# Expert places cut from 128 to 112, and the rows of each expert turned by VectorE instead of TensorE

### What does this kernel compute?

```python
combine = jnp.sum(jax.nn.one_hot(expert_id, N_EXPERTS) * weights[..., None], axis=1)
h = jax.nn.silu(jnp.einsum('td,edf->tef', xt, w_gate)) * jnp.einsum('td,edf->tef', xt, w_up)
y = jnp.einsum('tef,efd->td', h * combine[:, :, None], w_down)
```

### Which lines change?

Each expert has 112 places; the matmuls for gate and up move 112 columns, and down's output and the store have 112 rows. The load still takes 128 rows (the last 16 belong to the next expert), now as four transfers to 32 partitions each, which put four stretches of 256 features side by side; VectorE's transpose in 32x32 blocks writes `XET` directly, so that TensorE's transposes and the two copies from PSUM are gone. The first expert's rows are picked in turned form by matmuls with the token rows as the stationary side. The loops over experts are unrolled. The slots of the ring are assigned differently (the even experts hold slots 2, 1, 0), and three slabs of the next layer's input projection, not two, are loaded near the end of the expert stage, ahead of the store of the last expert. Four semaphores of the recurrent part are merged into two.

```diff
-C = 128
+C = 112
+XS_ROWS = -(-(SLOTS + P - C) // P) * P
+SETS = [(2, 1, 0), (3, 4, 5)]
...
-        w_outs = [slab(5), W_OUT2, W_OUT3, slab(4)]
+        w_outs = [slab(0), W_OUT2, W_OUT3, slab(1)]
...
+                expert_load(0, 0)
                 for k in range(3):
-                    expert_load(0, k, k)
-                expert_load(1, 3, 0)
+                    expert_load(1, k)
                 sp.wait_ge(y_made, count(l, y_made, TILES))
                 for k in range(1, 3):
-                    expert_load(1, 3 + k, k)
+                    expert_load(0, k)
...
+                def xe_load(first, q, signal):
+                    for i in range(4):
+                        src = xs[first, 256 * i:256 * i + 256].rearrange("(b s) n -> s b n", b=4)
+                        sp.dma_start(v3(XE[32 * i:32 * i + 32, q, :], 4), src).then_inc(signal, 16)
+                def rows_load(e):
+                    xe_load(slice(C * e, C * e + P), e % 2, xe_loaded[e % 2])
+                def ye_store(e):
                     sp.wait_ge(ye_act, count(l, ye_act, e + 1))
                     sp.wait_ge(ye_dve, count(l, ye_dve, e + 1))
+                    sp.dma_start(ys[C * e:C * e + C, :], YE[0:C, e % 2, :]).then_inc(ye_stored[e % 2], 16)
+                sp.wait_ge(scattered, l * (16 * 2 * TILES) + 16 * 2 * TILES)
+                rows_load(1)
+                rows_load(2)
+                for e in range(NE):
+                    if e + 3 < NE:
+                        sp.wait_ge(xet_ready, count(l, xet_ready, e + 1))
+                        rows_load(e + 3)
+                    if e + 2 < NE:
                         sp.wait_ge(gu_made, count(l, gu_made, e + 1))
+                        for k in range(2):
+                            expert_load(e + 2, k)
+                    if e >= 1:
                         sp.wait_ge(dn_made, count(l, dn_made, 2 * e))
+                        if e + 1 < NE:
+                            expert_load(e + 1, 2)
+                        ye_store(e - 1)
+                    if e == 15 and l + 1 < DEPTH:
+                        for n in range(3):
+                            w_in_load(l + 1, n)
+                ye_store(15)
...
+                def turn_rows(q):
+                    return dve.transpose(XET[:, q, :, :].rearrange("p c (b s) -> p c b s", b=4),
+                                         XE[:, q, :].rearrange("p (b f c) -> p c b f", b=4, c=KC))
+                def turn_e(e):
+                    dve.wait_ge(xe_loaded[e % 2], count(l, xe_loaded[e % 2], 64 * ((e + 1) // 2)))
+                    if e >= 2:
+                        dve.wait_ge(gu_made, count(l, gu_made, e - 1))
+                    turn_rows(e % 2).then_inc(xet_ready, 1)
...
+                turn_e(1)
+                h_mul(0)
+                for e in range(1, NE):
+                    if e + 1 < NE:
+                        turn_e(e + 1)
+                    h_mul(e)
+                    ye_copy(e - 1)
+                ye_copy(NE - 1)
...
-                    for half in range(2):
-                        ins = pe.matmul(PS[:, half, :], OH[0:r, p, :], X[0:r, t, 512 * half:512 * half + 512], start=(p == 0), stop=(p == TILES - 1),
-                                        skip_group_check=True)
-                        if p == TILES - 1:
+                    for c in range(KC):
+                        ins = pe.matmul(PS[:, c // 4, C * (c % 4):C * (c % 4) + C], X[0:r, t, c::KC], OH[0:r, p, :],
+                                        start=(p == 0 and c % 4 == 0), stop=(p == TILES - 1), skip_group_check=True)
+                        if p == TILES - 1 and c % 4 == 3:
                             ins.then_inc(xd_made, 1)
...
-                            ins = pe.matmul(PS[:, 2 + q, C * n:C * n + C], w[:, c, P * (n % 2):P * (n % 2) + P], XET[:, q, c, :],
+                            ins = pe.matmul(PS[:, 2 + q, C * n:C * n + C], w[:, c, P * (n % 2):P * (n % 2) + P], XET[:, q, c, 0:C],
...
+                g_step(0)
                 pe.wait_ge(slots_ready, count(l, slots_ready, 2))
+                for e in range(1, NE):
+                    g_step(e)
+                    d_step(e - 1)
+                d_step(NE - 1)
```

More of the change, by code:

```diff
@@ L64 @@
 C_ID, C_TRI, C_ONE, C_MASK, C_NEW, C_CS, C_SEL, C_P16, C_LIM, C_PRI, C_EC, C_GAP, C_IOTA, C_ROW, NCONST = np.cumsum(
-    [0, 128, 128, 128, 512, 256, 160, 8, 1, 4, 16, 16, 16, 16, 128]).tolist()
+    [0, 128, 128, 128, 512, 256, 160, 8, 1, MORE, 16, 16, 16, 16, 128]).tolist()
 RING = 6
 SLAB = KC * W
-FIRST_E = 12
-LOADS = [10, 9, 9, 9, 10, 10]
+SLABS = 6
+SETS = [(2, 1, 0), (3, 4, 5)]
+LOADS = [11, 10, 9, 9, 9, 9]
 PAIRS, HALVES = NB // 2, NB
@@ L91, in loaded, with e_slot, e_load @@
     return l * (16 * LOADS[slot]) + (k * 16 + 16)
-def eload(slot, i):
-    return i + (1 if slot in (1, 2, 3) else 2)
+def e_slot(e, k):
+    return SETS[e % 2][k]
+def e_load(e, k):
+    slot = e_slot(e, k)
+    return e // 2 + {0: 3, 1: 2}.get(slot, 1)
 def kv_seen(l, u):
@@ L135, in build @@
         dve_own, act_own, held = (lasting[n] for n in ["dve_own", "act_own", "held"])
-        ring_loaded = [ctx.enter_context(nc.semaphore(f"ring_loaded{i}")) for i in range(RING)]
+        ring_loaded = [ctx.enter_context(nc.semaphore(f"ring_loaded{i}")) for i in range(SLABS)]
         kv_loaded = [ctx.enter_context(nc.semaphore(f"kv_loaded{i}")) for i in range(KVS)]
@@ L451, in w_out_load, with expert_load @@
                 def w_out_load(n):
-                    sp.dma_start(w_outs[n], lay(a["w_out"], l)[:, n, :]).then_inc((ring_loaded[5], wo_loaded, wo_loaded, ring_loaded[4])[n], 16)
-                def expert_load(e, slot, k):
+                    sp.dma_start(w_outs[n], lay(a["w_out"], l)[:, n, :]).then_inc((ring_loaded[0], wo_loaded, wo_loaded, ring_loaded[1])[n], 16)
+                def expert_load(e, k):
+                    slot = e_slot(e, k)
                     src = lay(a[["w_gate", "w_up", "w_down"][k]], l)[bass.ds(e, 1)]
@@ L469, in _ @@
                     sp.dma_start(xs.rearrange("(p k) (j n) -> p (k j) n", p=P, n=256),
-                                 zero[:, :].unsqueeze(1).to_broadcast([P, SLOTS // P * 4, 256])).then_inc(xs_zeroed, 16)
-                    sp.dma_start(ys[NE * C:SLOTS, :].rearrange("(p k) (j n) -> p (k j) n", p=P, n=256),
-                                 zero[:, :].unsqueeze(1).to_broadcast([P, OVER * C // P * 4, 256])).then_inc(xs_zeroed, 16)
+                                 zero[:, :].unsqueeze(1).to_broadcast([P, XS_ROWS // P * 4, 256])).then_inc(xs_zeroed, 16)
+                    sp.dma_start(ys[NE * C:SLOTS, :].rearrange("s (j n) -> (s j) n", n=256).rearrange("(p k) n -> p k n", p=P),
+                                 zero[:, :].unsqueeze(1).to_broadcast([P, OVER * C * 4 // P, 256])).then_inc(xs_zeroed, 16)
                 sp.wait_ge(norm_ready, count(l, norm_ready, TILES + 1))
@@ L561, in _ @@
                 n_over = sp.value_load(over_i[0:1, 0:1], min_val=0, max_val=OVER)
[L563 to L573, removed]
                 for q in range(2):
@@ L582, in _ @@
                             src = lay(a[["w_gate", "w_up"][k]], l)[bass.ds(e, 1)].rearrange("e (p c) f -> (e p) (c f)", c=KC)
-                            sp.dma_start(slab(k), src).then_inc(ov_loaded[l], 16)
+                            sp.dma_start(slab(3 + k), src).then_inc(ov_loaded[l], 16)
                         src = lay(a["w_down"], l)[bass.ds(e, 1)].rearrange("e (k p) d -> p (e k) d", p=P)
[L585 to L588, removed]
+                        sp.dma_start(v3(slab(5), 2), src).then_inc(ov_loaded[l], 16)
+                        xe_load(bass.ds(i * C + NE * C, P), 0, ov_loaded[l])
+                        sp.wait_ge(ov_act[l], 2 * i + 2)
                         sp.wait_ge(ov_dve[l], 3 * i + 3)
@@ L595, in _ @@
                 sp.sem_inc(ov_done, 1)
-                next_slabs(False, [0, 1])
                 if l + 1 < DEPTH:
                     sp.wait_ge(v_used, count(l, v_used, 1))
-                    for n in range(2, RING):
+                    for n in range(3, RING):
                         w_in_load(l + 1, n)
@@ L915, in ye_copy @@
-                def ye_copy(e, q, wait_store):
+                    act.activation(SG[:, e % 2, 0:2 * C], PS[:, 2 + e % 2, 0:2 * C], ACT.Silu).then_inc(silu_ready, 1)
+                def ye_copy(e):
                     act.wait_ge(dn_made, count(l, dn_made, 2 * e + 1))
-                    if wait_store is not None:
-                        act.wait_ge(ye_stored[q], count(l, ye_stored[q], wait_store))
-                    act.activation(YE[:, q, 0:512], PS[:, 4 + 2 * q, :], ACT.Copy).then_inc(ye_act, 1)
+                    if e >= 2:
+                        act.wait_ge(ye_stored[e % 2], count(l, ye_stored[e % 2], 16 * (e // 2)))
+                    act.activation(YE[0:C, e % 2, 0:512], PS[0:C, 4 + 2 * (e % 2), :], ACT.Copy).then_inc(ye_act, 1)
@@ L921, in _ @@
                 act.wait_ge(xd_made, count(l, xd_made, 1))
```

(117 more changed lines are left out.)

111 lines of the change are left out of this document (23 added, 88 removed).

### What does the profiler show before the change?

The page is one execution under the profiler, slowest core; times in us unless marked ns, Lnnn a source line. Parts: engine busy times, 40 slices in busy tenths (PEclk is TensorE's granted clock), DMA queues, the critical chain, the costliest instruction groups (busy, mean ns, idle before and its releaser), DMA issues.

```text
span 1218.0 us, 20126 instructions
## 1 busy us (share of the span) xinstructions
PE 1118.5 (92%) x8142; PEld 845.0 (69%) x8142; DVE 539.4 (44%) x1178; ACT 321.0 (26%) x664; POOL 115.3 (9%) x123
## 2 busy tenths in 40 slices
PE   6999999998999999999399999999999999999940
PEld 5877667656875888887287766766678678888830
DVE  0247367776346211111664726676725541111128
ACT  1232375334111111111121335824421111111110
POOL 0000002131003100000300000213200230000030
PEclk9999999999998999999699999999999999999985
DMA  9592036365407799997840001626660289999853
GB/s 339 197 356 75 22 104 189 113 232 219 173 1 259 261 354 372 363 365 289 286 137 24 1 13 46 193 87 209 226 257 20 90 294 345 376 361 368 322 208 111
DMA packets 72165, 251.52 MB, mean 207 GB/s; under 512 B 9392, under 2 KB 27676, under 8 KB 60828
## 3 DMA queue, kind: packets, MB, share of 16 engines
q1 hardware_dynamic: 55804, 189.40, 43.1%
q0 software_dynamic: 16288, 61.09, 14.8%
HBM read 201.77 MB, written 52.49 MB: 209 GB/s over the span
## 4 chain that ended last, share of the span: by engine, by line
PE 85%; DVE 6%; DMA 5%; issue 2%; ACT 2%; POOL 0%; SPq 0%; DVEq 0%; ACTq 0%
PE PS L1967 19%; PE PS L1567 13%; PE PS L1974 9%; PE PS L1849 6%; PE PS L1734 4%; PE PS L1517 4%; PE PS L1769 3%; PE PS L1659 3%; PE PS L1702 2%; PE PS L1959 2%; PE PS L1618 2%; PE PS L1679 2%; PE PS L1903 2%; DMA ring<-in_cache,idx_i 2%; PE PS L1752 2%
## 5 line engine op out<-in xcount | busy, mean ns | idle before, releaser
L1967 PEld LDWEIGHTS PS<-arena,ring 128*128 128x128 f32 x2048 | 233.4, 192 | 17.1 <-issue 17.1
L1967 PE MATMUL PS<-arena,ring 128*128 128x128 f32 x2048 | 234.1, 275 | 1.8 <-DVE arena L1413 1.7
L1567 PE MATMUL PS<-xt_mem,ring 128*128 128x288 f32 x640 | 157.6, 407 | 0.0
L1567 PEld LDWEIGHTS PS<-xt_mem,ring 128*128 128x128 f32 x640 | 120.8, 190 | 35.9 <-issue 3.2
L1974 PE MATMUL PS<-ring,arena 128*128 128x512 f32 x256 | 114.8, 592 | 0.0
L1436 DVE TENSOR_TENSOR arena<-arena,PS 128x256 f32<-128x256 f32 x32 | 13.5, 421 | 219.2 <-ACT arena L913 219.2
L628 POOL DMA_INDIRECT ring<-in_cache,idx_i x48 | 45.6, 949 | 461.5 <-PE PS L1567 265.2
L1179 DVE STREAM_TRANSPOSE arena<-ring 128x1280 f32<-128x1280 f32 x48 | 70.3, 1493 | 28.1 <-DMA ring<-in_cache,idx_i 25.3
L913 ACT ACTIVATE arena<-PS 128x256 f32<-128x256 f32 x32 | 12.3, 384 | 260.2 <-PE PS L1967 260.2
L1974 PEld LDWEIGHTS PS<-ring,arena 128*128 128x128 f32 x256 | 46.4, 191 | 46.9 <-issue 46.9
L1442 DVE COPY arena<-PS 128x512 f32<-128x512 f32 x32 | 22.1, 692 | 88.7 <-PE PS L1974 88.7
(11 more groups left out here) (331 smaller groups left out, 1568.4 us busy)
## 6 DMA issues: line engine op xcount, KB each, us to landing
ring<-in_w_gate SPq DMA_DIRECT2D x32, 1024.0 KB, 6.8
ring<-in_w_up SPq DMA_DIRECT2D x32, 1024.0 KB, 9.0
ring<-in_w_down SPq DMA_DIRECT2D x32, 1024.0 KB, 8.7
ys<-arena SPq DMA_DIRECT2D x32, 512.0 KB, 9.0
arena<-xs SPq DMA_DIRECT2D x30, 512.0 KB, 9.5
ring<-in_w_in SPq DMA_DIRECT2D x12, 1024.0 KB, 13.3
xs<-zero SPq DMA_DIRECT2D x1, 12288.0 KB, 41.5
ys<-zero SPq DMA_DIRECT2D x1, 4096.0 KB, 51.4
```

The costliest lines, as they stand in the source:

```text
L1567: ins = pe.matmul(PS[:, bank, 0:n], w[:, c, P * j:P * j + P], xT[:, c, lo:lo + n], start=(c == 0), stop=(c == KC - 1))
L1967: ins = pe.matmul(PS[:, 2 + q, C * n:C * n + C], w[:, c, P * (n % 2):P * (n % 2) + P], XET[:, q, c, :], start=(c == 0), stop=(c == KC - 1))
```

### How fast was the old version?

| what | value |
|---|---|
| median of 3 runs | 1218.03 us (1216.3 to 1221.64) |
| span of the profiled execution | 1218.0 us |
| TensorE (PE) busy | 1118.5 us, 92% |
| VectorE busy | 539.4 us, 44% |
| ScalarE busy | 321.0 us, 26% |
| gate and up matmuls (L1967) | 2048, 19% of the chain that ended last |
| down matmuls (L1974) | 256, 9% of that chain |
| moved by DMA | 251.52 MB, mean 207 GB/s |

### What did the forecast say?

The expert stage was to turn from TensorE-bound to transfer-bound at 11.2 us a step. Saving 12.9 us per layer, 26 for two, and losing 5 at the boundary gave 1218 - 26 + 5 = 1197 us; predicted 1195, range 1172 to 1214.

### Faster or slower?

The kernel now needs 2.3% more time.

The kernel after takes 1250.38 us (median of 4 runs, 1238.2 to 1263.49), the kernel before, run beside it, 1219.84 us. The ratio is 1.0226, 95% interval 1.0176 to 1.0276: slower by about 27 us (the ratio leaves out the run of 1263.49 us).

A forecast was written before the change was run, and what follows sets the result against it.

The forecast's parts named there:

- The strongest other way that I named: Expert stage: half-rate 1 KB row reads, or over 112 tokens running the overflow loop; near 1235 us; slower given 0.08.
- the 368 that I reckoned with: Expert steps: transfer rate in GB/s, from 357/0.97, giving 11.2 us a step for 4.13 MB.
- My sum: Whole kernel: 1218 us less 26 for two layers, plus 5 at the layer boundary, 1197 us.
- 3.4, 6.8 and 0.9: Expert steps, us saved per layer: 14 steps at about 0.24, the unused lead, a shorter last gate-up.
- the transfer limit: Expert stage: turns from TensorE-bound to transfer-bound, a step taking 11.2 us; most of 55 us becomes waits.
- a turn, a copy and a filler pair: First expert, picked in turned form: its 0.93 us turn, a copy and a filler pair gone, 1.8 us per layer.
- 7.14 us down to 6.25 by 112/128: Expert steps: gate and up products shrink if time follows columns, an estimate; TensorE alone then needs 9.7 us a step.
- an unused lead of 6.8 us: Expert steps: up slabs land 9.0 us after issue, needed 15.8 us after it; 6.8 us gained per layer.
- a shorter last gate and up product: End of each layer's expert steps: the last gate-up is shorter, 0.9 us gained per layer.
- a zero fill that ran at 303 GB/s: Row loads in 1 KB pieces: charged little, since a zero fill in such pieces moved 12,288 KB in 41.5 us.
- 8.5 us of queue less 4 us: Layer boundary: last store behind three 1 MB slabs, less the time until its issue; 4 to 5 us lost, once.

### Why was the prediction wrong?

I forecast 1195 us and faster; the kernel took 1250.38 us, 2.3% more than before. The strongest other way that I named, either row reads at half the rate or an overflow, didn't come about either: in two windows of the steps the transfers ran at 355 and 352 GB/s, 4% below the 368 that I reckoned with and not at half of it, and the chain goes from the last store straight to the gathers, with no overflow work between.

**The main cause.** The change took 12.3 us of TensorE's work per layer out of the expert steps, and none of it arrived, because the steps became bound by transfers. What it added outside the steps lay on the path of the profiled execution: about 16 us on the ways to the expert products (6.4 and 9.9 us), where the first expert's rows are now picked in turned form, and 8.2 us for a store behind three slabs of the next layer. With seven eighths of the gate slabs' loads left out, TensorE was busy for all of a 130 us window, the steps of layer one took 162.2 us instead of 175.0, and the kernel took 1219.1 us, ratio 1.0009 (0.9988 to 1.003) to the kernel before. With the pick reading neighbouring features, the rows loaded in 4 KB pieces and two of the three slabs issued earlier, it took 1224.8 us, ratio 1.0018 (0.9987 to 1.005). So these costs together are the loss. How it divides among them isn't shown: with that pick alone the kernel took 1240.38 us, with the 4 KB pieces alone 1236.35, with the early slabs alone 1242.57, from three or four scattering runs each. In the profile of that pick alone the steps of layer one took 183.3 us for 175.0 and gave back more than the 5.0 us won ahead of them. So while the steps wait for transfers, time won ahead of them can turn into waits as well.

**How the miss splits.** My sum was 1197 us, and the profiled execution took 1244.1 us, 47 us more. About 25 us of it are the expert steps: counted from the second expert's products I forecast 11.1 us less in each layer (3.4, 6.8 and 0.9), and they took 0.3 and 2.4 us more. About 18 us are the ways to these products: forecast 1.8 us shorter, 6.4 and 7.9 us longer. The store is most of the rest, 3 to 4 us. So the largest failed step is the size of the transfer limit, the next the pick.

**The step that failed first: the pick of the first expert was booked as a gain.** I counted a turn, a copy and a filler pair as gone, 1.8 us a layer, and gave the new pick no price. It is 80 passes a layer in place of 20, each with a new stationary side of 128 columns read with gaps of 32 bytes. A pass started every 240 ns: 19.2 us a layer for 8.6 (20 passes at 430 ns; in layer one the last eight of them ran at a granted clock of 0.53 and took 7.05 us for 3.86, so the kernel before wasn't at its best there). The way to the second expert's gate products became 6.4 us longer in layer one, and the way to the first expert's 9.9 us longer in layer two. The 9.9 us aren't all the pick's: in the four other kernels with the same pick it was 7.6 to 12.5 us. Of the 6.4 us some 5.0 are the pick's: with neighbouring features picked, the second expert's products began at 407.06 us, for 412.01 in the change and 405.65 before. The 1.4 us left are the new way of its rows, with VectorE's turn of 2.05 us at the end. With neighbouring features as the stationary side, passes of the same number and shape had weight loads of 192 ns for 335, and 16 of them at a granted clock of 1.00 took 1.77 us for 3.80. The stride is the cause of the doubled price. The Trainium skill, page "SBUF — State Buffer", section "Door 1: The DMA port swizzle", says that SBUF reads pay a penalty for each access that crosses to a new line of 16 bytes; weight loads with a stride of 32 bytes agree with it here (335 against 192 ns), the transposes of the kernel before, which read the same stride in 110 ns, don't.

**Columns moved were not the price of the gate and up products.** I took 7.14 us down to 6.25 by 112/128. It stayed at 7.13 us, 111 ns a pass with 112 columns as with 128. The kernel before showed this already, in its router products, which move 20 columns:

```profile
376.36 1.11 PE L1890 MATMUL PS<-wr,xt_mem 128*64 128x20 f32 x16
377.40 1.96 PE L1890 MATMUL PS<-arena,xt_mem 128*128 128x20 f32 x16
```

Over a stationary side of 128x128, 16 passes took 1.96 us, 122 ns each. Over one of 64 columns 16 passes were through in the 1.04 us to the next row's start, 65 ns each. With at most 128 columns moved, the columns of the stationary side set the pace in these rows, and the gate and up products have 128 of them still. The Trainium skill, page "TensorE: Matmul & The Clock Gate", section "LDWEIGHTS (loading the stationary operand)", gives the time of a weight load in ns as its columns over 1.2, an estimate of 107 ns for 128. The pace of 111 ns agrees; the weight loads themselves show 192 ns in the trace. As the transfers bind, this error alone cost the prediction little: an estimate from the steps, 10.57 us against some 11.2 for the transfers, has the same limit.

**Transfer-bound was right, its size wasn't.** I forecast that the steps would turn from TensorE to the transfers, at 11.2 us a step plus an unused lead of 6.8 us (up slabs landed 9.0 us after their issue and were needed 15.8 us after it) and a shorter last gate and up product, a gain of some 11 us a layer. The stretch became 0.3 us longer in layer one and 2.4 us longer in layer two. Two things were mis-sized. The rate: I charged nothing for row loads in 1 KB pieces, reasoning from a zero fill that ran at 303 GB/s; but 303 is lower than the 368 GB/s of my own sum, so that row spoke against me. The rate was 355 and 352 GB/s at share 1.04 and 1.03, and with rows in 4 KB pieces it was 369 and 371, and the stretches 5 and 10 us shorter than in the change. And the lead: even with 4 KB pieces the stretches were 170.0 and 167.2 us, where my sum asked for 163.6 (174.7 less 3.4, 6.8 and 0.9). The 1 KB pieces are the likeliest reason for the lower rate, not a proven one. With the pick reading neighbouring features in both kernels, 4 KB pieces brought 371 GB/s for 346 in layer two, but 343 for 340 in layer one, where something that no run isolates held the rate down.

**The late store: right in kind, half in size.** I forecast 4 to 5 us: 8.5 us of queue less 4 us until the store is issued. The store took 10.85 us for 2.62, 8.2 us more. The queue did start empty, as I had it. The transfer engines stood still until the slabs were issued (first row), and then ran at a mean of 270 GB/s until the store had landed (second row), for the 368 that I had divided by:

```profile
579.40:585.00 5.60, 5.60 (x19) 2.68 (x18) 1.08 (x2) 0.95 (x2) 0.00 (x0) 1.00 0.00 1
585.00:598.64 13.64, 1.99 (x5) 0.53 (x3) 0.69 (x1) 1.88 (x2) 0.00 (x0) 0.75 0.80 270
```

The three slabs are two of 1 MB and one of 640 KB, 2.6 MB and not 3, and the store of expert 14, 448 KB, went ahead of them. From 585.00 us all of it with the last store took 13.6 us. Less the 2.62 us that the store took in the kernel before, that is 11.0 us of queue and not 8.5, and the last store was issued 2.8 us into it and not 4. Why the rate was so low isn't known. Putting the store first moved the cost to the gather behind it (9.77 us for 5.28); issuing two of the three slabs earlier took 4.2 us off the two together. The ring's new order is what holds the first slab back: it lies where the last even expert's down slab is. The other two were free earlier, but the program issues all three together.

**A small further cost.** After its longest waits (2.83, 2.37 and 2.26 us) the granted clock of TensorE dropped, and the gate and up products behind them took 8.89, 9.00 and 9.00 us for the 7.37 behind the shorter waits, 4.8 us in all. They are inside the stretches above; whether they cost time there, or only took the place of a later wait, isn't shown.

### What carries over to other kernels?

When an engine is full and the transfers beside it show a share near 1, price the change by the transfers, and expect that work taken off the engine turns into waits, while what is added before or after the stretch isn't hidden by them. Time won ahead of such a stretch can be given back in it. A matmul that moves 128 columns or fewer costs by its stationary side: count the weight loads, and look at how that side is read, before calling an operand swap free. If a store or a gather ends a stage, no big load should be issued just ahead of either.

### What did the runs show of the hardware?

A weight load of 128x128 f32 for a product took 335 ns at a stride of 32 bytes and 192 ns without a gap; a pass started every 240 and every 111 ns, at a granted clock of 1.00 in both cases. During the strided passes the clock fell further on (0.77 at 383 to 391 us, 0.66 at 395 to 403 us in the kernel after), and the pass stayed at 240 to 250 ns. Transposes with the same stride in the stationary side took 110 ns each; why they escape isn't known.

The granted clock of TensorE can fall within a stretch with only short waits. A window of the kernel after, with the 2.83 us wait and the slow products behind it:

```profile
534.50:546.22 11.72, 8.90 (x65) 8.93 (x66) 2.60 (x2) 0.00 (x0) 0.00 (x0) 0.85 1.04 348
```

The mean of 0.85 comes from a part of the window near 1.2 GHz (0.56 from 537.32 to 541.00 us) and the rest at 2.4 GHz (1.00 from there to 546.22 us); behind a wait of 1.55 us, from 551.20 to 558.57 us, the clock held at 1.00. The length of the last wait doesn't decide it alone: with rows in 4 KB pieces the products behind a wait of 2.47 us took 7.37 us, and with the pick reading neighbouring features those behind one of 1.83 us took 9.00.

Times of the transfer-bound kernels scatter somewhat more: 1238.2 to 1254.9 us (1.3%) in only three runs of the change, without that of 1263.49 us, while ten runs of the kernel with most of the gate loads left out stayed within 1215.19 to 1224.91 us (0.8%), and thirteen of the kernel before within 1214.9 to 1226.05 us (0.9%).
